# Reordering the front stage: first products ahead of the parameter tile, squares kept together, later products ahead of late turns

## The chip, the cores and the metric

The kernel runs on one core of a Trainium2 chip. The metric is the device time of one execution in microseconds (us); lower is better. A median over several executions is given, and one execution was profiled. The engines are called PE (matrix multiply), DVE (vector), ACT (scalar activation), POOL and SP (here only an issuer of DMAs). Each engine works through its own list of instructions in order and waits on semaphores for the others.

## The reference

The whole program is two transformer-like blocks on 512 latent rows and 256 context rows of width 1024: a state-space mixer, attention, two mixture-of-experts layers, and a second block with a gated recurrence, pooling, sparse attention and a feed-forward part. The change touches only how the first block begins:

```
silu_c, silu_cc = silu(c), silu(c_ctx)
mods_l = silu_c  @ ada_w[0] + ada_b[0]        # shift, scale, gate ... of the latent rows
mods_c = silu_cc @ ada_w[0] + ada_b[0]        # the same for the context rows
h_lat = rmsnorm(x,   norm1_w[0]) * (1 + sc1l) + sh1l
h_ctx = rmsnorm(ctx, norm1_w[0]) * (1 + sc1c) + sh1c
o_ctx, o_lat = ssd_mixer(h_ctx, h_lat, ...)   # begins with h @ in_w
```

## The kernel before

The function `prologue` (the front stage) makes `h` in transposed form, split into a high and a low part (`hh`, `hl`), for the projection stage `ssd_project` that follows. A stage ends when all engines have reached its end.

**Modulation chunks.** The shift and the scale are four chunks of 512 columns of `ada_w`, 2 MB each, in the order 0, 2, 1, 3: chunks 0 and 1 of the list give shift and scale of the first half of the features, chunks 2 and 3 of the list those of the second half. A chunk i goes through seven steps on three engines: `products(i)` on PE (L365 to L375; needs the chunk's ring slot and `copied` of the chunk before), `copy(i)` on ACT (L381), `sums(i)` on PE (L387; needs `filed` of the chunk before), `add(i)` of the bias on DVE (L394), `turn(i)` on PE (L401, four small transposes), `file(i)` on DVE (L412 and L416). The chunks share one PSUM bank for the products and one for sums and turns.

**Rows.** Four tiles of 128 latent rows and two of context rows arrive by DMA. ACT squares each (L688), DVE adds epsilon (L736), ACT takes the root (L712, L721), DVE inverts it (L738), and ACT (two tiles, L715) and DVE (four tiles, L752 and L757) scale the rows. PE then transposes them in 16 groups (`turn(n)`, L644): groups 0 to 3 are the latent rows of the first four feature blocks, 4 to 7 the context rows of the same blocks, 8 to 15 the same for the last four blocks. For each group ACT applies scale and shift out of PSUM (`leave(n)`, L695), POOL makes the high part (L631) and DVE the low part (`lows(n)`, L744). `leave(0)` waits for `filed` of two chunks, `leave(8)` for `filed` of four; `turn(n)` reuses the PSUM bank of group n - 4, `leave(n)` the buffer of group n - 4 when its low part is made.

**Parameter tiles.** 384 rows of small parameters are gathered and transposed: the first 128 by L651 (needs the small DMAs that ACT issues) and DVE's L747, the other 256 by L670 (needs `rest_in`, 13 DMAs that SP issues at L596 and L597) and DVE's L764.

**Fillers.** `keep_busy(pe, env, 7, n)` (L311) issues n matrix multiplies whose result nobody reads; each shows as two instructions.

**The ring.** 2 MB chunks of weights are loaded by SP into three slots in order (L184); the load of chunk k waits until chunk k - 3 has been used. Chunks 0 to 3 are the modulation chunks, chunk 4 (256 KB) and chunk 5 (2 MB) belong to the projection. POOL cuts chunk 4 into parts ahead of group 8 (`cut_ahead`, L151 and L134). SP issues in this order: chunk 0, four latent tiles, chunk 1, two context tiles, chunk 2, the 13 DMAs of `rest`, then chunks 3 to 6 as they come free.

Of the kernel before, what the change touches and what calls it, by code (L numbers as in the profile page):

```python
# [12 lines left out]
ACT = mybir.ActivationFunctionType  # L13
AX = mybir.AxisListType

P = 128
# [28 lines left out]
SLOTS = 3  # L45
# [262 lines left out]
def keep_busy(pe, env, bank, n):  # L308

    for _ in range(n):  # L310
        pe.matmul(env.ps[:, bank, 2 * P:4 * P], env.ident[:], env.ident[:].unsqueeze(1).broadcast_to([P, 2, P]), start=True, stop=True,  # L311
                  skip_group_check=True)
# [233 lines left out]
def prologue(env, base, hT):  # L546
# [3 lines left out]
    nc, ins, ps, ring = env.nc, env.ins, env.ps, env.ring_  # L550
# [4 lines left out]
    with Stage(env, base) as st:  # L555
# [26 lines left out]
        @block.sync  # L582
        def _(sp):
            def rows_to(i):
                sp.dma_start(x[:, i, :], env.xin[i]).then_inc(x_in[min(i, NL)], 16)

            ring.load_to(sp, 1)
            for i in range(NL):
                rows_to(i)
            ring.load_to(sp, 2)  # L590
            for i in range(NL, NT):
                rows_to(i)
            ring.load_to(sp, SLOTS)
            sp.wait_ge(clear_s, 1)
            for lines, t, r, k in rest:
                sp.dma_start(rows[r:r + k, t, :], lines).then_inc(rest_in, 16)  # L596
            sp.dma_start(env.dtb[:], ins["ssd_dt_bias"].rearrange("a b c -> a (b c)").partition_broadcast(P)).then_inc(rest_in, 16)  # L597
            ring.load_to(sp, len(ring.ends) + SLOTS)
            sp.wait_ge(rest_in, 16 * (len(rest) + 1))
# [33 lines left out]
        @block.tensor  # L633
        def _(pe):
            def turn(n):
                o, m, u, k = groups[n]
                if n >= 4:
                    pe.wait_ge(out, n - 3)
                if u == 0:
                    pe.wait_ge(scaled_a, 2)  # L640
                pe.wait_ge(scaled_v, 2 * u + 2)
                for j in range(o // P, (o + m) // P):
                    a = j * P - o
                    tr = pe.transpose(ps[:, n % 4, a:a + P], x[:, j, k * P:(k + 1) * P], env.ident[:])  # L644
                tr.then_inc(turned, 1)

            pe.wait_ge(ident_s, 1)
            pe.wait_ge(given_in, 32)
            pe.transpose(ps[:, 6, 0:16], given, env.ident[0:16, 0:16]).then_inc(given_turned, 1)
            pe.wait_ge(first_in, 16 * len(first))  # L650
            pe.transpose(ps[:, 0, 0:P], rows[:, 0, :], env.ident[:]).then_inc(params_turned, 1)  # L651
            keep_busy(pe, env, 7, 3)
            mod.products(pe, 0, at[0])
            mod.sums(pe, 0)
            mod.turn(pe, 0)
            for n in range(4):
                turn(n)
            keep_busy(pe, env, 7, 6)
            mod.products(pe, 1, at[1])
            mod.sums(pe, 1)  # L660
            keep_busy(pe, env, 7, 1)
            mod.turn(pe, 1)
            for n in range(4, 8):
                turn(n)
            keep_busy(pe, env, 7, 2)
            mod.products(pe, 2, at[2])
            mod.sums(pe, 2)
            pe.wait_ge(rest_in, 16 * (len(rest) + 1))
            for t in range(1, tiles):
                tr = pe.transpose(ps[:, 6, (t + 1) * P:(t + 2) * P], rows[:, t, :], env.ident[:])  # L670
            tr.then_inc(params_turned, 1)
            mod.turn(pe, 2)
            for n in range(8, 12):
                turn(n)
            keep_busy(pe, env, 7, 4)
            mod.products(pe, 3, at[3])
            mod.sums(pe, 3)
            keep_busy(pe, env, 7, 1)
            mod.turn(pe, 3)
            for n in range(12, len(groups)):  # L680
                turn(n)
            keep_busy(pe, env, 7, 9)

        @block.scalar
        def _(act):
# [17 lines left out]
            for v in range(2):  # L703
                act.activation(env.cond[:, :, v], ps[:, 6, 8 * v:8 * v + 8], ACT.Silu)
            act.drain().then_inc(cond_s, 1)
            for i in range(NL):
                act.wait_ge(x_in[i], 16)
                square(i)
                if i == 0:
                    mod.copy(act, 0)  # L710
            act.wait_ge(eps_in, 1)
            act.activation(rstd[:, 0:NL], ss[:, 0:NL], ACT.Sqrt).then_inc(rooted, 1)  # L712
# [9 lines left out]
            act.wait_ge(mod.filed, 2)  # L722
            for n in range(8):
                leave(n)
                if n == 5:
                    mod.copy(act, 2)
            mod.copy(act, 3)
            act.wait_ge(mod.filed, 4)
# [4 lines left out]
        def _(dve):  # L733
# [21 lines left out]
            inverse_roots(NL, NT, 1)  # L755
            for i in range(NL, NT):
                dve.tensor_scalar(x[:, i, :], x[:, i, :], rstd[:, i:i + 1], None, ALU.mult).then_inc(scaled_v, 1)  # L757
            for n in range(6):
                lows(n)
            mod.add(dve, 2)  # L760
            for n in range(6, 8):
                lows(n)
            dve.wait_ge(params_turned, 2)
            dve.tensor_copy(env.cols[:, P:tiles * P], ps[:, 6, 2 * P:(tiles + 1) * P])  # L764
            mod.file(dve, 2)
            mod.add(dve, 3)
            mod.file(dve, 3)
            for n in range(8, len(groups)):
                lows(n)


def products(pe, out, x, y, start, stop):
# [3776 lines left out]
```

## Time and profile before

| | |
|---|---|
| median of 3 executions | 3340.61 us (3337.88 to 3342.04) |
| the profiled execution | 3340.2 us |
| its span, first to last instruction | 3338.2 us |
| PE busy | 3144.3 us, 94% of the span |
| DVE, ACT, POOL busy | 1357.4, 966.9, 846.8 us |
| mean granted TensorE clock | 0.982 |
| first matrix multiply of the projection stage | 66.44 us after the span's start |

The front stage is the first 66.4 us, 2% of the span. The 2.0 us between the span and the execution's time lie outside the instructions. Views of the trace give a start, a duration (us), an engine, a source line, an operation with output <- input, a count, and in brackets how long the engine stood idle before and which instruction ended that.

### The profile page before, as it was taken

How to read it: one execution, taken by the hardware profiler on the slowest of the kernel's cores; microseconds unless marked ns; L12 is line 12 of the kernel's file. 1: busy time of each engine (PE TensorE's matmuls, PEld its weight loads, DVE VectorE, ACT ScalarE, POOL GpSimd, SP SyncE). 2: the span in 40 equal slices, each digit the busy share in tenths (PEclk: the TensorE clock that was granted, in tenths of full speed). 3: DMA queues.
4: the chain of work that ended last, by engine and by line, in shares of the span. 5: the costliest groups of instructions: out<-in, count | busy, mean ns of one | idle time of the engine just before them, and what ended most of it. 6: DMA issues, size and time to landing. Idle time of an engine off the chain costs nothing. (4 is left out here: it accounts for less than half of the span.)

```text
span 3338.2 us, 42309 instructions
## 1 busy us (share of the span) xinstructions
PE 3144.3 (94%) x16972; PEld 2038.6 (61%) x16972; DVE 1357.4 (41%) x2164; ACT 966.9 (29%) x2175; POOL 846.8 (25%) x595
## 2 busy tenths in 40 slices
PE   6999999999879999999899799998999999899998
PEld 4778887778633333347687333333877646678887
DVE  2128876884321111115774221213627843433321
ACT  3111225763212221214463101011343321432211
POOL 4433333860001111032401000000433103334442
PEclk9999999999989999999999899999999999999999
DMA  6444455433299999974204999998223134132240
GB/s 221 165 168 139 158 172 189 166 133 114 106 375 403 395 403 394 402 284 158 100 2 164 392 421 421 421 421 345 68 81 117 67 114 145 55 128 101 76 143 28
DMA packets 271965, 697.24 MB, mean 209 GB/s; under 512 B 15936, under 2 KB 62876, under 8 KB 269468
## 3 DMA queue, kind: packets, MB, share of 16 engines
q1 hardware_dynamic: 263516, 672.44, 52.7%
q0 software_dynamic: 6528, 16.78, 1.9%
q10 hardware_dynamic: 1728, 5.33, 0.4%
q8 instruction: 135, 2.21, 0.3%
q14 instruction: 58, 0.48, 0.0%
HBM read 647.30 MB, written 47.22 MB: 208 GB/s over the span
## 5 line engine op out<-in xcount | busy, mean ns | idle before, releaser
L777 PE MATMUL ps<-h_parts,weights_high 128*128 128x512 f32 (+3 forms) x2560 | 737.2, 373 | 4.2 <-PEq L267 4.0
L134 POOL TENSOR_TENSOR weights_low<-ring,weights_high 128x1024 fp32r<-128x1024 f32 (+1 forms) x205 | 500.3, 2444 | 683.0 <-ACT weights_high L127 671.6
L777 PEld LDWEIGHTS ps<-h_parts,weights_high 128*128 128x128 f32 (+2 forms) x2560 | 460.7, 187 | 108.6 <-issue 17.2
L777 PE MATMUL ps<-h_parts,weights_low 128*128 128x512 f32 (+2 forms) x1280 | 475.2, 371 | 0.0
L2451 PE MATMUL ps<-area 128*64 128x512 f32 (+1 forms) x1728 | 298.6, 595 | 0.2
L777 PEld LDWEIGHTS ps<-h_parts,weights_low 128*128 128x128 f32 (+1 forms) x1280 | 239.8, 187 | 45.8
L2451 PEld LDWEIGHTS ps<-area 128*64 128x64 f32 (+1 forms) x1728 | 87.9, 123 | 195.2 <-issue 195.2
L127 ACT ACTIVATE weights_high<-ring 128x1024 fp32r<-128x1024 f32 x133 | 138.8, 1053 | 233.8 <-PE ps L777 215.0
L2666 PE MATMUL ps<-area 128*64 128x512 f32 x832 | 188.3, 605 | 14.5 <-ACT area L2757 7.0
L777 PE MATMUL ps<-weights_high,h_parts 128*128 128x512 f32 x608 | 196.1, 398 | 0.5 <-DVE h_parts L3766 0.5
L1242 DVE SCALAR_TENSOR_TENSOR area<-area,param_columns 128x772 f32<-128x772 f32 x128 | 184.2, 1439 | 9.6
L128 POOL CAST weights_high<-ring 128x1024 fp32r<-128x1024 f32 x50 | 53.4, 1067 | 378.8 <-PE ps L777 245.8
L2666 PEld LDWEIGHTS ps<-area 128*64 128x64 f32 x832 | 69.2, 139 | 124.8 <-issue 123.0
L2438 POOL DMA_INDIRECT summed_rows<-area,picked_context_half_rows x16 | 23.0, 1436 | 452.6 <-DVE area L2587 423.2
L2451 PE MATMUL ps<-ring,area 128*32 128x512 f32 (+1 forms) x768 | 137.3, 595 | 0.1
L777 PEld LDWEIGHTS ps<-weights_high,h_parts 128*128 128x128 f32 x608 | 114.4, 188 | 34.3 <-issue 7.5
L777 PE MATMUL ps<-weights_high,y_parts 128*128 128x512 f32 x384 | 125.5, 399 | 0.0
L777 PE MATMUL ps<-weights_low,h_parts 128*128 128x512 f32 x304 | 119.9, 394 | 0.0
L311 PE MATMUL ps<-identity 128*128 128x256 f32 x478 | 117.2, 400 | 2.0 <-PEq L267 1.2
L2666 PE MATMUL ps<-ring,area 128*64 128x512 f32 x432 | 102.7, 622 | 14.6 <-DMA ring<-in_moe_w 5.5
L777 PE MATMUL ps<-weights_high,hidden_parts 128*128 128x512 f32 x352 | 110.6, 395 | 0.6 <-PEq L267 0.6
L2451 PE MATMUL ps<-weight_parts,area 128*64 128x512 f32 (+1 forms) x576 | 108.6, 606 | 2.5 <-ACT area L2540 2.5
(539 smaller groups left out, 4866.0 us busy)
## 6 DMA issues: line engine op xcount, KB each, us to landing
area<-in_moe_w SPq DMA_DIRECT2D x106, 2048.0 KB, 23.6
ring<-in_moe_w SPq DMA_DIRECT2D x51, 2048.0 KB, 24.0
weight_parts<-in_moe_w SPq DMA_DIRECT2D x34, 2048.0 KB, 24.5
ring<-in_ada_w SPq DMA_DIRECT2D x24, 2048.0 KB, 8.5
ring<-in_ssd_in_w SPq DMA_DIRECT2D x12, 2048.0 KB, 8.0
ring<-in_w_in SPq DMA_DIRECT2D x11, 2048.0 KB, 8.2
ring<-in_w_ffn_in SPq DMA_DIRECT2D x10, 2048.0 KB, 7.7
area<-x_dram SPq DMA_DIRECT2D x12, 1024.0 KB, 7.4
```

What stands on the lines that cost most here:

```text
L127: return eng.activation(hi, src, ACT.Copy)
L128: return eng.tensor_copy(hi, src)
L134: pool.tensor_tensor(lo, views[k][:, ks, cols], hi, ALU.subtract).then_inc(self.low_p, 1)
L311: pe.matmul(env.ps[:, bank, 2 * P:4 * P], env.ident[:], env.ident[:].unsqueeze(1).broadcast_to([P, 2, P]), start=True, stop=True, skip_gro ...
L777: mm = pe.matmul(out, a, b, start=start and n == 0, stop=stop and n == 2)
L1242: last = dve.scalar_tensor_tensor(c, pad[:, f % 2, j:j + width], col(env, "ssd_conv_w", j * 32 + f), c, ALU.mult, ALU.add)
L2438: pool.indirect_dma_start(out=halves, out_offset=at(env.spots_c, e), in_=yc[e % 2], in_offset=None, compute_op=ALU.add).then_inc(added, 16)
L2451: mm = pe.matmul(ps[i * n:(i + 1) * n, bank, :], x, w, start=first, stop=last, skip_group_check=True)
L2666: mm = pe.matmul(ps[i * L:(i + 1) * L, bank, :], x, w, start=first, stop=last, skip_group_check=True)
```

## The change

PE's order is rewritten: chunk 0's products and sums stand ahead of the first parameter tile; chunk 1's products stand ahead of the first group of turns and its sums between turns 1 and 2; chunk 2 and chunk 3 follow their turns with no filler between; the transposes of the other parameter tiles go behind chunk 3's turn. Of 26 fillers 14 are left. ACT loads the table for the root early by a one-element activation whose result is not used, copies chunk 0 behind the second square and chunk 2 one group earlier. DVE's bias sum and filing of chunk 2 stand among the low parts of the first half, and the copy of the parameter tiles behind the second low part of the second half. SP issues chunk 3 ahead of the 13 small DMAs.

```diff
@@ sync
-            ring.load_to(sp, SLOTS)
+            ring.load_to(sp, SLOTS + 1)
             sp.wait_ge(clear_s, 1)
             for lines, t, r, k in rest:
@@ tensor
+            mod.products(pe, 0, at[0])
+            mod.sums(pe, 0)
             pe.wait_ge(first_in, 16 * len(first))
             pe.transpose(ps[:, 0, 0:P], rows[:, 0, :], env.ident[:]).then_inc(params_turned, 1)
-            keep_busy(pe, env, 7, 3)
-            mod.products(pe, 0, at[0])
-            mod.sums(pe, 0)
             mod.turn(pe, 0)
-            for n in range(4):
+            keep_busy(pe, env, 7, 4)
+            mod.products(pe, 1, at[1])
+            for n in range(2):
                 turn(n)
-            keep_busy(pe, env, 7, 6)
-            mod.products(pe, 1, at[1])
             mod.sums(pe, 1)
-            keep_busy(pe, env, 7, 1)
+            for n in range(2, 4):
+                turn(n)
             mod.turn(pe, 1)
             for n in range(4, 8):
                 turn(n)
-            keep_busy(pe, env, 7, 2)
             mod.products(pe, 2, at[2])
             mod.sums(pe, 2)
+            mod.turn(pe, 2)
+            for n in range(8, 12):
+                turn(n)
+            mod.products(pe, 3, at[3])
+            mod.sums(pe, 3)
+            keep_busy(pe, env, 7, 1)
+            mod.turn(pe, 3)
             pe.wait_ge(rest_in, 16 * (len(rest) + 1))
             for t in range(1, tiles):
                 tr = pe.transpose(ps[:, 6, (t + 1) * P:(t + 2) * P], rows[:, t, :], env.ident[:])
             tr.then_inc(params_turned, 1)
-            mod.turn(pe, 2)
-            for n in range(8, 12):
-                turn(n)
-            keep_busy(pe, env, 7, 4)
-            mod.products(pe, 3, at[3])
-            mod.sums(pe, 3)
-            keep_busy(pe, env, 7, 1)
-            mod.turn(pe, 3)
@@ scalar
             act.drain().then_inc(cond_s, 1)
+            act.activation(junk[:, 0:1], env.cond[:, 0, 0:1], ACT.Sqrt, scale=0.0)
             for i in range(NL):
                 act.wait_ge(x_in[i], 16)
                 square(i)
-                if i == 0:
+                if i == 1:
                     mod.copy(act, 0)
...
-                if n == 5:
+                if n == 4:
                     mod.copy(act, 2)
@@ vector
-            for n in range(6):
+            for n in range(8):
                 lows(n)
-            mod.add(dve, 2)
-            for n in range(6, 8):
-                lows(n)
-            dve.wait_ge(params_turned, 2)
-            dve.tensor_copy(env.cols[:, P:tiles * P], ps[:, 6, 2 * P:(tiles + 1) * P])
-            mod.file(dve, 2)
+                if n == 4:
+                    mod.add(dve, 2)
+                if n == 6:
+                    mod.file(dve, 2)
             mod.add(dve, 3)
             mod.file(dve, 3)
             for n in range(8, len(groups)):
                 lows(n)
+                if n == 9:
+                    dve.wait_ge(params_turned, 2)
+                    dve.tensor_copy(env.cols[:, P:tiles * P], ps[:, 6, 2 * P:(tiles + 1) * P])
```

PE at the opening of the program, from the transpose of the conditions (L649) to chunk 1's products; L373 are products, L387 sums, L401 turns of a chunk, L311 fillers, L651 or L653 the parameter tile:

```order
 L649 MATMUL ps<-identity,area 128x16 [waits bank0_12,bank0_15]
-L651 MATMUL ps<-identity,area 128x128 [waits bank0_13]
-L311 MATMUL ps<-identity 128x256 x3
 L373 MATMUL ps<-ring,area 32x512 [waits slot0_landed,bank0_0]
 L373 MATMUL ps<-ring,area 32x512 x7
 L387 MATMUL ps<-area 2x512 [waits bank0_2]
+L653 MATMUL ps<-identity,area 128x128 [waits bank0_13]
 L401 MATMUL ps<-identity,area 128x2 [waits bank0_4]
 L401 MATMUL ps<-identity,area 128x2 x3
+L311 MATMUL ps<-identity 128x256 x4
+L373 MATMUL ps<-ring,area 32x512 [waits slot1_landed,bank0_2]
+L373 MATMUL ps<-ring,area 32x512 x7
```

Chunk 0's products now wait only for the conditions and their own ring slot, and chunk 1's stand ahead of the row transposes (L644) that they followed.

PE between the context turns of the first half (groups 4 to 7, waits bank0_25 and bank0_27) and the first turns of the second half (group 8); first before:

```order
L644 MATMUL ps<-identity,area 128x128 [waits bank0_25,bank0_27]
L644 MATMUL ps<-identity,area 128x128
L311 MATMUL ps<-identity 128x256 x2
L373 MATMUL ps<-ring,area 32x512 [waits slot2_landed,bank0_2]
L373 MATMUL ps<-ring,area 32x512 x7
L387 MATMUL ps<-area 2x512 [waits bank0_2,bank0_6]
L670 MATMUL ps<-identity,area 128x128 [waits bank0_14]
L670 MATMUL ps<-identity,area 128x128
L401 MATMUL ps<-identity,area 128x2 [waits bank0_4]
L401 MATMUL ps<-identity,area 128x2 x3
L644 MATMUL ps<-identity,area 128x128 [waits bank0_25,bank0_24,bank0_27]
```

and the same place after the change:

```order
L644 MATMUL ps<-identity,area 128x128 [waits bank0_25,bank0_27]
L644 MATMUL ps<-identity,area 128x128
L373 MATMUL ps<-ring,area 32x512 [waits slot2_landed,bank0_2]
L373 MATMUL ps<-ring,area 32x512 x7
L387 MATMUL ps<-area 2x512 [waits bank0_2,bank0_6]
L401 MATMUL ps<-identity,area 128x2 [waits bank0_4]
L401 MATMUL ps<-identity,area 128x2 x3
L644 MATMUL ps<-identity,area 128x128 [waits bank0_25,bank0_24,bank0_27]
```

The fillers and the two transposes of the parameter tiles are gone from here; the latter stand behind chunk 3's turn now.

ACT from the silu of the conditions to the scaling of the latent rows; its lines are numbered two or one lower after the change (L704 is L702, L688 is L686, L712 is L711, L715 is L714), L381 is the copy of a chunk:

```order
-L704 ACTIVATE conditions<-ps 128x8 [waits bank0_17]
-L704 ACTIVATE conditions<-ps 128x8
-L688 ACTIVATE area<-area 128x1024 [waits bank0_8]
 L381 ACTIVATE area<-ps 128x512 [waits mod_chunks_used]
-L688 ACTIVATE area<-area 128x1024 [waits bank0_9]
-L688 ACTIVATE area<-area 128x1024 [waits bank0_10]
-L688 ACTIVATE area<-area 128x1024 [waits bank0_11]
-L712 ACT_TABLE_LOAD
-L712 ACTIVATE area<-area 128x4 [waits bank0_21]
```

and after the change:

```order
L702 ACTIVATE conditions<-ps 128x8
L704 ACT_TABLE_LOAD
L704 ACTIVATE area<-conditions 128x1
L686 ACTIVATE area<-area 128x1024 [waits bank0_8]
L686 ACTIVATE area<-area 128x1024 [waits bank0_9]
L381 ACTIVATE area<-ps 128x512 [waits mod_chunks_used]
L686 ACTIVATE area<-area 128x1024 [waits bank0_10]
L686 ACTIVATE area<-area 128x1024 [waits bank0_11]
L711 ACTIVATE area<-area 128x4 [waits bank0_21]
```

The table load has moved ahead of the first square, and the copy of chunk 0 waits behind the second square and no longer behind the first.

## Rows read from the trace of the kernel before

**Rows 1.** Windows, 66 to 150 us: busy time per engine, clock, DMA share, GB/s.

```profile
66.00:150.00 84.00, 83.70 (x390) 64.16 (x390) 17.76 (x19) 13.20 (x21) 44.24 (x32) 1.00 0.47 164
```

**Rows 2.** Timeline of PE in the front stage: start, us, engine, instruction, count [idle before].

```profile
11.76 0.48 PE L651 MATMUL ps<-identity,area 128*128 128x128 f32 x1 [5.35 <-DMA area<-in_ssd_conv_w]
...
14.72 2.43 PE L373 MATMUL ps<-ring,area 128*32 128x512 f32 x16
17.88 1.02 PE L387 MATMUL ps<-area 128*2 128x512 f32 x2 [0.73 <-ACT area L381]
19.75 0.41 PE L401 MATMUL ps<-identity,area 2*128 2x2 f32 x4 [0.85 <-DVE area L394]
25.53 3.67 PE L644 MATMUL ps<-identity,area 128*128 128x128 f32 x16 [5.37 <-ACT area L715]
...
31.91 1.92 PE L373 MATMUL ps<-ring,area 128*32 128x512 f32 x16
...
40.03 1.94 PE L644 MATMUL ps<-identity,area 128*128 128x128 f32 x8 [3.19 <-DVE area L757]
41.77 1.69 PE L311 MATMUL ps<-identity 128*128 128x256 f32 x4
43.39 1.92 PE L373 MATMUL ps<-ring,area 128*32 128x512 f32 x16
...
48.25 1.97 PE L644 MATMUL ps<-identity,area 128*128 128x128 f32 x16
50.05 1.89 PE L311 MATMUL ps<-identity 128*128 128x256 f32 x8
...
60.63 5.51 PE L311 MATMUL ps<-identity 128*128 128x256 f32 x18
```

**Rows 3.** Timeline of ACT in the front stage.

```profile
6.81 1.28 ACT L704 ACT_TABLE_LOAD   x1 [6.81 <-issue]
8.10 0.25 ACT L704 ACTIVATE conditions<-ps 128x8 f32<-128x8 f32 x2
10.31 1.06 ACT L688 ACTIVATE area<-area 128x1024 f32<-128x1024 f32 x1 [1.97 <-DMA area<-in_x]
...
17.23 0.60 ACT L381 ACTIVATE area<-ps 128x512 f32<-128x512 f32 x1 [5.77 <-PE ps L373]
...
21.54 1.28 ACT L712 ACT_TABLE_LOAD   x1
...
23.28 2.19 ACT L715 ACTIVATE area<-area 128x1024 f32<-128x1024 f32 x2 [0.24 <-DVE area L738]
...
37.73 2.77 ACT L695 ACTIVATE area<-ps,modulation_columns 128x512 f32<-128x512 f32 x4
...
57.31 3.25 ACT L695 ACTIVATE area<-ps,modulation_columns 128x512 f32<-128x512 f32 x5 [2.85 <-DVEq L417]
```

**Rows 4.** Timeline of DVE in the front stage.

```profile
19.01 0.68 DVE L394 TENSOR_TENSOR area<-ps,area 2x512 f32<-2x512 f32 x1 [6.45 <-PE ps L387]
...
60.00 4.82 DVE L744 TENSOR_TENSOR h_parts<-area,h_parts 128x512 fp32r<-128x512 f32 x7 [0.51 <-POOL h_parts L631]
```

**Rows 5.** DMA views at issues 0.81, 1.3-2.3, 3.43, 22.18 us: size, us to landing.

```profile
ring<-in_ada_w SPq DMA_DIRECT2D x1, 2048.0 KB, 8.3
...
area<-in_x SPq DMA_DIRECT2D x2, 512.0 KB, 9.3
...
ring<-in_ada_w SPq DMA_DIRECT2D x1, 2048.0 KB, 15.7
...
ring<-in_ada_w SPq DMA_DIRECT2D x1, 2048.0 KB, 11.7
```

**Rows 6.** Timeline of SP: start, and how long the two issues took.

```profile
11.63 7.57 SPq L596 DMA_DIRECT2D area<-in_ssd_conv_w x2
```

**Rows 7.** Windows of 0.5 us; the granted clock is the third number from the end.

```profile
22.50:23.00 0.50, 0.00 (x0) 0.00 (x0) 0.00 (x0) 0.49 (x2) 0.00 (x0) 0.62 1.04 406
29.00:29.50 0.50, 0.50 (x3) 0.41 (x3) 0.00 (x0) 0.00 (x0) 0.00 (x0) 0.55 1.06 414
```

## Prediction

> **What bounds the kernel now.** I first looked at how far the front stage is a thing of its own. Right behind it PE is busy 83.70 of 84 us at the full clock level, with DMA at 0.47 [rows 1]: the projection is bound by PE, its loads wait for slots that PE frees, and so it starts as a block when the front ends. No step there waits for a fixed moment. I therefore take every microsecond by which the front ends earlier as one off the end, and the question is only when the front ends.
>
> Next I read the three engines' timelines and looked at each place for what came last. The front has two gates: the first `leave` at 37.73 and the ninth at 57.31 [rows 3]. After the ninth, four engines run a fixed tail (groups 8 to 15): DVE's last low part ends at 60.00 + 4.82 = 64.82 [rows 4], PE's nine fillers at 60.63 + 5.51 = 66.14 [rows 2], and the next stage begins 0.3 us later.
>
> Going back from 37.73: chunk 1's products run 31.91 to 33.83 and the chain copy, sums, add, turn, file and the context rows' root takes the 3.90 us from there to the gate. Products 1 stand behind turns 0 to 3 (25.53, after 5.37 us of waiting for ACT's scaling) and six fillers [rows 2]. The scaling ended at 23.28 + 2.19 = 25.47 and came late because ACT stood 5.77 us in front of copy 0 until 17.23, with three squares and a table load queued behind it [rows 3]; copy 0 waited for products 0 (14.72), which stood behind the parameter tile (11.76, itself after 5.35 us of waiting for a small DMA) and three fillers [rows 2]. Chunk 0 had landed at 0.81 + 8.3 = 9.1 [rows 5]. So some 5.6 us of waiting at the opening travel down the chain, and the turns ahead of products 1 add the rest.
>
> **The change part by part.** I lay the new order out with the durations of the old rows.
>
> Opening. Products 0 start at 9.1. The row took 2.43 us, starting at the low level, and 1.92 for the same work later [rows 2]; bounds are 1.92 and its double, 3.84, so they end by 11.0 to 12.9. Copy 0 now stands behind square 1. The first square began at 10.31; two tiles land 9.3 us (median) after issues at 1.3 and 1.9 [rows 5], so the second at about 11.5, and square 1 ends near 12.8. Copy 0 (0.60) ends at 13.5 either way. Sums 1.02, parameter transpose (0.48 at most), add 0.68 and turn 0.41 [rows 2, 4], and two smaller operations on DVE, the copy of the tile and the filing, at my estimate of 0.3 each, with gaps of 0.1: 16.6. The two remaining squares are done by then (13.5 and twice 1.25 make 16.0). Epsilon takes 0.3, root and inverse 0.46 (from the load's end at 22.82 to 23.28), the scaling 2.19 [rows 3]: it ends at 19.6, against 25.47.
>
> Table load. It leaves the path between squares and root, 1.28 us [rows 3]. I price this at zero: scaling at 19.6 or 20.9 is hidden by products 1 (below). At the new place ACT is free from 8.4 to 10.31 [rows 3]; 1.28 and a one-element activation of 0.2 end at 9.9, hidden by the tile's landing.
> On that the Trainium skill (ScalarE: Activation LUTs, section What ACT_TABLE_LOAD costs) speaks against the change: it gives each switch a drain of 1.38 us on top of 1.28, 2.66 in all. By that the first square would start at 11.2, everything to the turn of chunk 0 0.9 later, and the result would be 0.9 worse, 3327.4. The trace does not agree: the load at 6.81 is followed by its activation at 8.10, with no drain between [rows 3].
>
> Products 1. PE's turn 0 ends at 16.4; four fillers are eight instructions, 1.89 at the full level [rows 2] and 3.4 at 0.42 each (41.77, x4 in 1.69): ready at 18.3 to 19.8. Chunk 1 lands at 3.43 + 15.7 = 19.1 [rows 5]. So products 1 run from 19.2 to 19.8 on and end at 21.1 to 21.7, not 33.83. This is the main gain, 12.1 to 12.7 us, and its floor is now a DMA.
>
> First gate. Behind products 1 PE does turns 0 and 1 (1.0, by 1.97 for 16 [rows 2]), sums 1 (1.02; copy 1 was ready meanwhile), turns 2 and 3 (1.0, covering add), turn 1 (0.41); then file, epsilon and root, 0.95 (what the old 3.90 leaves after copy 0.60, sums, add, turn and gaps of 0.25): 4.4 us, 0.5 more than the old 3.90. The context rows (1 MB behind chunk 1; 4 MB moved between 9.1 and 19.1, so 0.4 MB per us) are there at 21.7 and their squares done by 25. The gate opens at 25.5 to 26.1; I take 25.9, a gain of 11.8.
>
> Between the gates, 19.58 us before. PE drops two fillers (1.69) and four (1.89) from the chain [rows 2]. The pair at 41.77 had a use: PE had stood 3.19 us waiting for the context rows (40.03), and turns and fillers ran at the low level, so that products 2 ran in 1.92 at the full one. Now products 2 follow the turns directly and I let them run low, +1.7. Gain 3.58 - 1.7 = 1.9; bounds 3.6 (full level) and 0. Copy 2 one group earlier on ACT costs groups 5 to 7 a wait for products 2, but group 8 needs chunk 3 far later. DVE's add 2 and file 2 keep pace: PE and ACT reach them after `lows(4)` and `lows(6)`.
>
> Transfers. SP's first small DMA of `rest` already waited 7 us at its issue [rows 6], until chunk 2 was handed on; chunk 3 takes that place. At 0.4 MB per us chunk 2 lands at 26.9, chunk 3 at about 32, the 13 small ones and chunk 4 behind it at 34 to 35. Products 3 need chunk 3 at 38, POOL chunk 4 after group 7 at 36 with 5 us to spare, PE the small ones at 43. I price the move at zero, and as a gain too: in the old order chunk 3 came at 22.18 + 11.7 = 33.9 [rows 5], early enough as well.
>
> Tail. The parameter copy (0.4) between `lows(9)` and `lows(10)` is covered by the 1.3 us between DVE's end and PE's. The fillers' own end varies with the clock: 18 instructions take 4.2 to 7.6 at 0.236 to 0.42 each, of which -1.3 (then DVE ends last) to +2.1 reach the end. Middle: 0.
>
> Sum: 11.8 + 1.9 = 13.7 us. The profiled execution took 3340.2, 0.4 below the median of the runs shown: **3326.5 us**.
>
> **The rivals.** *PE cools (gain mostly lost).* The granted clock fell to its lower level, 1.2 of 2.4 GHz, at about 22.6, with PE idle since 20.16, and rose at 29.45, with the turns running from 25.53 on [rows 2, 7]; those 16 turns took 3.67 instead of 1.97 [rows 2]. Twelve fillers are gone. At the low level throughout, chunk 0's sums cost +1.0, four fillers +1.5, products 1 +1.8, sums 1 +1.0, eight turns ahead of and eight around it +1.8: the first gate gains 4.7, not 11.8. Sums 2 and 3 (+2.0), turns 8 to 11 (+1.7), products 3 (+1.8) turn the 1.9 into -3.6. Total 1.1: 3339, no change. Half of it: 3333. Against it: PE has work through most of 9.1 to 25 now, as it had from 11.8 to 20.2 before, when products 0 sped up as they ran and the fall came only in the idle time behind. The Trainium skill (TensorE: Matmul & The Clock Gate, section HAM oscillation — how this bites in real kernels) tells of kernels that fall back to half rate in every idle gap; by that rule it would be the first of these cases.
>
> *Slower: the low level reaches the projection.* Place: the last nine fillers and the first matrix multiplies after them, where PE is the bound [rows 1]. Price: +2.1 for the fillers, then 0.5 us for each microsecond at the low level. With the front's gain down to 1.1 it is slower by over 0.2% (6.7 us) only if the level stays low for more than (6.7 + 1.1 - 2.1) / 0.5 = 11 us behind the front; 20 us would give 3346. Against it: in the one recovery shown the level rose while the turns and fillers still ran [rows 7].
>
> *The DMA queue.* If chunk 3 ahead of `rest` delays the small DMAs or chunk 4 beyond PE's and POOL's need, each microsecond past 40 (POOL) costs one. Landing at 46 would give 3333. It decides nothing below 5 us more than I reckon.
>
> *Hidden anyway.* If the projection's first loads, not the front, set its start, nothing is won: 3340. Chunk 5 would have to come after 52; its issue follows products 2 at 33, and a free 2 MB takes 5 to 8 us.
>
> **How the numbers follow.** Forecast (gain 11 to 17: all bounds at their best give 12.2 + 3.6 + 1.3 = 17.1) 0.64; partly cold PE or a late DMA (gain 6 to 11) 0.20; no change (gain under 6) 0.12; slower 0.04. The forecast's own range is 3323 to 3329; with the second case, and part of its end left out, the range is 3323 to 3333. 0.2% (6.7 us, up to 3333.9) is about what this measurement can tell from no change. Faster: 0.64 + 0.19 (a sliver of the second case falls short of 6.7), 0.83; same 0.13; slower 0.04.
>
> **What would show it.** Right: products 0 at about 9.1, first square unmoved at 10.3, table load at 8.4; products 1 within 1 us of 19.5; the first `leave` near 26 and the ninth near 43.5; the projection's first instruction near 52.7. Wrong: granted clock at the low level between 13 and 25; PE waiting for `rest_in` or POOL for chunk 4; DVE idle in front of a filing with low parts queued behind; or all of this in place and the later stages longer by the same amount.

## The result, and the profile after

The changed kernel took **3321.43 us** (median of 5, 3319.73 to 3329.34) beside 3340.06 (median of 5, 3337.88 to 3342.04): ratio **0.9948**, 95% interval 0.9935 to 0.9962 (the ratio on record; the two medians alone give 0.9944). It is faster, by 13 to 22 us by that interval, and 5.1 us faster than the forecast of 3326.5, 1.6 us below the range. Measured again with another 5 executions it took 3325.12, ratio 0.9959 (0.9947 to 0.9972), which is where the forecast stood (3326.5 / 3340.06 = 0.9959). So there are two questions: did the front stage do what was forecast, and where do 4 us between two measurements of one kernel come from?

PE's timeline in the front stage of the changed kernel, the same view as [rows 2] (a q behind an engine's name, as in PEq, means its instruction sequencer):

```profile
9.05 3.64 PE L373 MATMUL ps<-ring,area 128*32 128x512 f32 x16 [2.79 <-DMA ring<-in_ada_w]
13.39 1.87 PE L387 MATMUL ps<-area 128*2 128x512 f32 x2 [0.71 <-ACT area L381]
...
17.15 3.77 PE L311 MATMUL ps<-identity 128*128 128x256 f32 x8
20.85 1.92 PE L373 MATMUL ps<-ring,area 128*32 128x512 f32 x16
22.71 1.09 PE L644 MATMUL ps<-identity,area 128*128 128x128 f32 x8
...
29.30 1.06 PE L644 MATMUL ps<-identity,area 128*128 128x128 f32 x8 [3.19 <-DVE area L756]
30.30 1.92 PE L373 MATMUL ps<-ring,area 128*32 128x512 f32 x16
...
37.06 1.92 PE L373 MATMUL ps<-ring,area 128*32 128x512 f32 x16
...
45.82 5.17 PE L311 MATMUL ps<-identity 128*128 128x256 f32 x18
...
51.30 0.64 PE L777 MATMUL ps<-h_parts,weights_high 128*64 128x512 f32 x2 [0.30 <-PEq L267]
```

ACT's timeline, the same view as [rows 3]:

```profile
8.26 1.28 ACT L704 ACT_TABLE_LOAD   x1
9.56 0.20 ACT L704 ACTIVATE area<-conditions 128x1 f32<-128x1 f32 x1
10.23 1.06 ACT L686 ACTIVATE area<-area 128x1024 f32<-128x1024 f32 x1 [0.47 <-DMA area<-in_x]
...
18.20 2.19 ACT L714 ACTIVATE area<-area 128x1024 f32<-128x1024 f32 x2 [0.24 <-DVE area L737]
...
27.00 2.77 ACT L693 ACTIVATE area<-ps,modulation_columns 128x512 f32<-128x512 f32 x4
...
42.50 3.24 ACT L693 ACTIVATE area<-ps,modulation_columns 128x512 f32<-128x512 f32 x5 [2.86 <-DVEq L417]
```

The shape is the forecast one. Products 0 start with chunk 0's landing; the table load is over before the first latent tile; the scaling ends at 20.4, hidden by products 1; the first `leave` comes at 27.00 (37.73 before, 25.9 forecast), the ninth at 42.50 (57.31; 43.6), the projection at 51.30 (66.44; 52.74). The front gained 15.14 us, 13.7 forecast.

One thing differs: up to about 20.8 us PE's work takes nearly twice as long as the same work behind it (products 0 3.64 against 1.92 for products 1, sums 0 1.87 against 1.02), so PE ran at the lower level there. The clock column does not show it, here in the window of the fillers:

```profile
17.00:20.50 3.50, 3.50 (x11) 2.65 (x10) 1.93 (x5) 2.40 (x3) 0.00 (x0) 1.00 1.04 418
```

In all 14 profiles it reads 1.00 up to its first fall. Ahead of that fall the level is therefore read from durations in this document, behind it from the column.

The span fell by 18.6 (3338.2 to 3319.6), more than the front gained. The missing 3.5 us are behind the front. Windows of the kernel before, cut at the projection's start and around its attention stage (the first numbers are the length and PE's busy time):

```profile
66.40:1485.00 1418.60, 1376.17 (x7828) 846.75 (x7830) 580.73 (x857) 417.07 (x1151) 400.78 (x336) 0.99 0.66 244
1485.00:1780.00 295.00, 276.94 (x2612) 223.75 (x2608) 199.48 (x356) 148.96 (x304) 60.37 (x46) 0.99 0.24 85
1780.00:3338.20 1558.20, 1451.89 (x6344) 944.65 (x6344) 558.21 (x917) 376.48 (x680) 365.46 (x166) 0.98 0.51 199
```

and of the changed kernel at the same instructions, within 0.3 us:

```profile
51.30:1469.50 1418.20, 1378.29 (x7828) 848.27 (x7830) 580.24 (x857) 417.18 (x1151) 401.23 (x336) 0.99 0.66 244
1469.50:1761.00 291.50, 276.91 (x2612) 223.71 (x2608) 197.12 (x356) 148.99 (x304) 60.39 (x46) 0.99 0.24 86
1761.00:3319.60 1558.60, 1450.44 (x6340) 944.92 (x6344) 557.91 (x916) 376.47 (x680) 365.58 (x166) 0.98 0.51 198
```

PE does the same 276.9 us of work in the middle stretch and idles 18.1 us in one and 14.6 in the other. The waits there say for whom; first before, then after (total, times, longest):

```profile
PE ps L3358 <- DVE area L3454: 10.3, 15, 2.3
```

```profile
PE ps L3358 <- DVE area L3454: 7.2, 15, 1.8
```

L3358 and L3454 are the scores and a PSUM copy of attention, code that the change does not touch. Is this 3.1 us chance, or does it come with the change? That is what the first runs were for.

### The profile page after: what moved, and what is told of

It reads as the page before. It is cut to its first block and busy times, and to the rows that moved or that the text cites. A ratio compares the mean times of both kernels' runs of the same rounds, so it can differ in the third digit from the quotient of the medians.

```text
span 3319.6 us, 42258 instructions
## 1 busy us (share of the span) xinstructions
PE 3139.0 (95%) x16944; PEld 2033.6 (61%) x16948; DVE 1354.1 (41%) x2164; ACT 967.1 (29%) x2176; POOL 846.9 (26%) x595
## 5 line engine op out<-in xcount | busy, mean ns | idle before, releaser
L2666 PE MATMUL ps<-area 128*64 128x512 f32 x832 | 188.0, 604 | 16.1 <-ACT area L2757 7.0
L311 PE MATMUL ps<-identity 128*128 128x256 f32 x454 | 112.3, 404 | 2.0 <-PEq L267 1.2
```

The source lines that it names most:

```text
L2666: mm = pe.matmul(ps[i * L:(i + 1) * L, bank, :], x, w, start=first, stop=last, skip_group_check=True)
```

## The experiments

Twelve runs, two of them of unaltered kernels, each with one profile and some timed executions beside the kernel before. A profile shows where each gate of the front stood and what it waited for, while the medians of five executions of one kernel lie up to 4 us apart; most verdicts below rest on the gates. The table gives them all. "Rest" is the span less the projection's start.

| run | first leave | ninth leave | projection | rest | profiled us | ratio (95%) |
|---|---|---|---|---|---|---|
| before | 37.73 | 57.31 | 66.44 | 3271.8 | 3340.2 | 1 |
| changed | 27.00 | 42.50 | 51.30 | 3268.3 | 3321.64 | 0.9948 (0.9935, 0.9962) |
| after_again | 26.76 | 42.25 | 50.95 | 3273.6 | 3326.57 | 0.9959 (0.9947, 0.9972) |
| before_again | 38.26 | 57.93 | 67.07 | 3269.6 | 3338.77 | 1.0 (0.9991, 1.0009) |
| delay | 27.68 | 45.77 | 68.73 | 3267.9 | 3338.6 | 1.0 (0.9991, 1.0008) |
| middle_fillers | 25.60 | 45.33 | 53.16 | 3269.9 | 3325.18 | 0.9965 (0.9952, 0.9978) |
| old_opening | 28.54 | 46.62 | 54.45 | 3267.8 | 3324.2 | 0.9958 (0.9941, 0.9974) |
| late_products1 | 28.91 | 46.27 | 55.23 | 3271.7 | 3328.93 | 0.9956 (0.9939, 0.9972) |
| no_opening_filler | 28.19 | 46.99 | 55.52 | 3264.0 | 3321.56 | 0.9958 (0.9942, 0.9975) |
| no_early_table | 27.16 | 46.81 | 55.29 | 3264.1 | 3321.45 | 0.9955 (0.9938, 0.9972) |
| warm_gap | 25.34 | 42.45 | 50.91 | 3274.0 | 3326.89 | 0.9947 (0.9934, 0.9961) |
| warm_throughout | 25.44 | 40.93 | 48.77 | 3267.4 | 3318.19 | 0.9953 (0.9939, 0.9966) |
| old_sp | 25.63 | 45.30 | 53.79 | 3270.5 | 3326.36 | 0.9967 (0.9953, 0.998) |
| short_end | 25.55 | 42.52 | 50.35 | 3267.4 | 3319.78 | 0.9951 (0.9935, 0.9966) |

### The same kernels again, and the front pushed back

Two runs repeat the changed kernel and the kernel before with no edit. The third keeps the new order and pushes the projection back:

```diff
-            keep_busy(pe, env, 7, 9)
+            keep_busy(pe, env, 7, 9 + 32)
```

**after_again.** 

> The changed kernel once more, unaltered. Theory 1 (all of the gain is made in the front stage; the 3.4 us beyond the front's 15.1 are the chance pace of the expert layers' weight transfers): gates at 27.0 and 42.5 and the projection at 51.3 again within 0.3 us, the later stages longer or shorter by some us than in the first profile; median between 3320 and 3327. Theory 2 (the later stages gain something too, always): the stretch from 1485 to 1780 us of the kernel before is again about 3.8 us shorter, median 3320 to 3322.

**before_again.** 

> The kernel before once more, unaltered: a ratio of 1.000 and its interval, which is what this measurement can tell from no change. Theory 1: its first expert layer varies by some us between profiles as well, so that its projection starts at 66.4 again and the time behind it differs from 3271.8 us by 1 to 5. Theory 2: the time behind the projection's start is 3271.8 us again within 1 us.

**delay.** 

> The changed kernel with 32 more fillers at the front's end, 15.1 us at 0.47 each: the new order, with the projection starting when it did before, at 66.4. Theory 1: time as before, 3340 within 3, ratio 0.999 to 1.001. Theory 2 (the later gain belongs to the new program): 3336 to 3337, ratio 0.999 or less. A third, that the gain depends on when the later loads start, also gives 3340, but with the later stages as long as in the kernel before in the profile.

The rest was 3273.6 in the second profile of the changed kernel, the longer of the two by 5.3, and 3269.6 in the second of the kernel before, the shorter by 2.2. Theory 2, by which the later stages always gain, does not fit that. The second profile of the changed kernel, cut as above:

```profile
50.95:1469.23 1418.28, 1376.91 (x7828) 846.14 (x7830) 580.10 (x857) 416.34 (x1151) 400.64 (x336) 0.99 0.66 244
1469.23:1762.78 293.55, 276.94 (x2612) 223.78 (x2608) 198.68 (x356) 148.96 (x304) 60.16 (x46) 0.99 0.24 86
1762.78:3324.50 1561.72, 1455.60 (x6340) 946.55 (x6344) 556.86 (x916) 376.25 (x680) 366.69 (x166) 0.97 0.51 198
```

The third run alone does not part the theories. Its projection starts at 68.73, 2.3 later than in the kernel before (its ninth leave came 3.3 late, see below), and that adds 0.0007 to what either theory gives: 1.0007 and 0.9997, both inside its interval (0.9991 to 1.0008). All executions on record tell more: 56 of the kernel before average 3338.2, ten of the changed kernel 3323.8. That is 14.4 less, where the fronts of their profiles lie 15.1 to 16.1 apart; a further gain of 3.5 behind the front would have made it 18.6 or more. Over the 14 profiles the rest lies between 3264.0 and 3274.0, mean 3269.1; in the three whose projection starts after 66 the mean is 3269.8, in the other eleven 3269.0. So theory 1 holds as far as these runs can tell: the change gains what the front gains, and the rest moves by up to 10 us between profiles whatever the front does.

One thing in my expectations was wrong: I put the moving stretch down to weight transfers of the expert layers. The first pair of profiles shows it in attention, in PE's waits for DVE, but that is the smaller part. Cut exactly at the end of the multiplies ahead of attention and at the start of the projection multiplies behind it, the stretch ahead of attention took 1416.3 to 1420.2 over the 14 profiles, attention 290.4 to 294.1 (294.1 and 292.9 in the kernel before, 290.4 to 293.1 in the others), and the stretch behind it 1553.5 to 1561.7. Between the two profiles of the changed kernel 3.1 of the 5.3 us lie in that last stretch: PE was busy 5.2 us longer there with the same number of instructions, at a granted clock of 0.97 instead of 0.98, while its waits for the expert layers' weights came to 23.3 and 23.1. The executions of delay point the same way: the seven with a mean clock of 0.983 to 0.985 took 3331.8 to 3338.6, the five at 0.981 took 3340.7 to 3344.8 (less cleanly in the other kernels). So the clock in the later stages goes with the movement. What lowers it, and why DVE is sooner or later in attention, I did not pursue.

### What the fillers in the middle hid or cost

```diff
+            keep_busy(pe, env, 7, 2)
             mod.products(pe, 2, at[2])
...
+            keep_busy(pe, env, 7, 4)
             mod.products(pe, 3, at[3])
```

**middle_fillers.** 

> The changed kernel with the two fillers ahead of products 2 and the four ahead of products 3 put back. The step of the prediction that was off (1.9 us between the gates, 4.1 measured) took products 2 at the low level. Theory 1 (PE stays at the high level, so the fillers were pure delay): the ninth leave comes 2.8 us later, at 45.3, six fillers at 0.47; time up by 2.8. Rival (the fillers lay in waiting time): ninth leave at 42.5 to 43.5.

The ninth leave came at 45.33 as theory 1 said, but not by its sum: the first leave was 1.4 earlier than in the changed kernel and the way from first to ninth 4.2 longer. PE's timeline of this run shows why:

```profile
27.90 1.06 PE L644 MATMUL ps<-identity,area 128*128 128x128 f32 x8 [3.19 <-DVE area L758]
28.80 1.60 PE L311 MATMUL ps<-identity 128*128 128x256 f32 x4
30.33 2.99 PE L373 MATMUL ps<-ring,area 128*32 128x512 f32 x16
...
38.07 1.89 PE L311 MATMUL ps<-identity 128*128 128x256 f32 x8
```

Turns ran in 1.06, the fillers behind them slowed down and products 2 took 2.99: the clock fell here during the fillers, though PE was at work:

```profile
29.00:29.50 0.50, 0.50 (x3) 0.39 (x2) 0.50 (x1) 0.43 (x1) 0.50 (x2) 0.61 1.06 414
```

The fillers cost their time, since nothing waits behind them, but a single run does not give their price, because the clock's level is not the same in every run. That became the question.

### Undoing one part at a time

Products 0 and sums 0 behind the parameter tile and three fillers again; turns 0 to 3 ahead of products 1 again; no fillers ahead of products 1; no early table load:

```diff
+            pe.wait_ge(first_in, 16 * len(first))
+            pe.transpose(ps[:, 0, 0:P], rows[:, 0, :], env.ident[:]).then_inc(params_turned, 1)
+            keep_busy(pe, env, 7, 3)
             mod.products(pe, 0, at[0])
             mod.sums(pe, 0)
-            pe.wait_ge(first_in, 16 * len(first))
-            pe.transpose(ps[:, 0, 0:P], rows[:, 0, :], env.ident[:]).then_inc(params_turned, 1)
```

```diff
             keep_busy(pe, env, 7, 4)
-            mod.products(pe, 1, at[1])
-            for n in range(2):
+            for n in range(4):
                 turn(n)
+            mod.products(pe, 1, at[1])
             mod.sums(pe, 1)
-            for n in range(2, 4):
-                turn(n)
```

```diff
-            keep_busy(pe, env, 7, 4)
             mod.products(pe, 1, at[1])
```

```diff
-            act.activation(junk[:, 0:1], env.cond[:, 0, 0:1], ACT.Sqrt, scale=0.0)
```

**old_opening.** 

> The changed kernel with products 0 behind the parameter tile and three fillers again, all else new. By the prediction's chain: products 0 at 14.7, sums 0 to 18.9, turn 0 at 20, scaling to 24.4 (no table load on the way), products 1 from 22 to 24, first leave 29 to 30 instead of 27.0: the opening alone is worth 2 to 3 us. Rival (products 1 ahead of the turns does it all, the opening is hidden under chunk 1's landing): first leave within 1 us of 27.0.

**late_products1.** 

> The changed kernel with turns 0 to 3 ahead of products 1 again (without the six fillers between), all else new. By the prediction's chain: turns from 20.4 to 22.5 or 24 by the clock level, products 1 from then on, copy, sums, add, turn and the rest 3.9 behind: first leave at 28.3 to 30. Rival (the order of turns and products 1 is worth nothing, the gain was the fillers'): first leave within 0.7 us of 27.0.

**no_opening_filler.** 

> The changed kernel without the four fillers ahead of products 1. They ran from 17.15 to 20.9 at the low level and held products 1 up by 1.5 us past chunk 1's landing at 19.3. Theory 1 (the fillers are needed only for the clock): products 1 start at 19.3 but run low, 3.6 instead of 1.9, and the first leave is at 27.0 to 28.5. Rival (pure delay): products 1 in 1.9, first leave at 25.5.

**no_early_table.** 

> The changed kernel without the one-element root activation, so that the table is loaded between the squares and the root again. The prediction priced the move at zero: scaling ends 1.3 later, at 21.7, still ahead of products 1's end, first leave unchanged within 0.3 us of its clock case. Rival (the load is on the path): first leave 1.3 later, at 28.3.

The old opening gives the first leave at 28.54, 1.5 behind the changed kernel and 0.5 below what I expected: products 1 began at 22.39 instead of 20.85. Turns ahead of products 1 give 28.91, 1.9 behind. Neither alone is the 10.7 us of the first gate. The six fillers between turn 3 and products 1 are out in both; putting them and both old orders back together was not run, so how the remaining 7.3 us split is not measured. The single differences do not simply add, because one part hides another. In old_opening the scaling ended at 21.51 + 2.19 = 23.70, after products 1 had begun (22.39). With the turns ahead of them as well, products 1 would have had to wait for it, then for four turns (1.97 to 3.67, [rows 2]) and six fillers (2.98): by this estimate they would start at 28.6 to 30.4, 6 to 8 us later.

Without the opening's fillers products 1 did start at the landing, and ran low, as theory 1 had it. The first leave came at 28.19, 1.2 later than with the fillers: they held products 1 up and still paid.

```profile
19.57 3.64 PE L373 MATMUL ps<-ring,area 128*32 128x512 f32 x16 [2.74 <-DMA ring<-in_ada_w]
```

The early table load is worth nothing at the first gate: 27.16 without it, within 0.2. ACT loads at 15.96 and the root follows at 17.89, when DVE has added epsilon, so the load lies in ACT's own wait:

```profile
15.96 1.28 ACT L710 ACT_TABLE_LOAD   x1
17.89 0.21 ACT L710 ACTIVATE area<-area 128x4 f32<-128x4 f32 x1 [0.65 <-DVE area L734]
```

But that run's ninth leave came at 46.81, 4.3 behind the changed kernel's, with PE's order the same. PE's rows and the clock (third number from the end) of that run; the first window lies in PE's wait:

```profile
29.46 1.94 PE L644 MATMUL ps<-identity,area 128*128 128x128 f32 x8 [3.19 <-DVE area L755]
31.33 3.57 PE L373 MATMUL ps<-ring,area 128*32 128x512 f32 x16
...
37.85 3.47 PE L644 MATMUL ps<-identity,area 128*128 128x128 f32 x16
```

```profile
27.50:28.00 0.50, 0.00 (x0) 0.00 (x0) 0.46 (x1) 0.50 (x2) 0.02 (x1) 0.87 1.03 401
30.00:33.00 3.00, 3.00 (x15) 1.39 (x17) 3.00 (x4) 0.57 (x1) 2.62 (x3) 0.50 0.97 290
```

The clock was at the lower level, 1.2 GHz, where in the first profile of the changed kernel it stayed at 2.4 from 27 to 40:

```profile
27.00:40.00 13.00, 8.30 (x63) 3.97 (x64) 8.33 (x13) 5.91 (x11) 8.65 (x10) 1.00 0.91 319
```

Six runs have one order of PE up to products 2. Turns 4 to 7 and products 2 ran at the full level in the two profiles of the changed kernel; in delay, no_early_table and old_sp turns took 1.94 and products 2 3.57 to 3.64; in short_end the level fell between the two (products 2 in 3.43). Same instructions, same 3.19 us of waiting, different outcomes.

The other runs with this wait add to that. Of the twelve profiles in which PE stands these 3.19 us, the clock fell inside the wait in seven (both of the kernel before, delay, old_opening, late_products1, no_early_table, old_sp), within 1.3 us behind it in three (middle_fillers, no_opening_filler, short_end), and not before 44 us in two, the profiles of the changed kernel. The late ninth leaves of old_opening, late_products1 and no_opening_filler are this too. No kernel shows both outcomes, so whether the level is lost by chance of the execution or by something in each kernel is not shown.

### Filling PE's wait, and the rest of the opening

```diff
             mod.turn(pe, 1)
+            keep_busy(pe, env, 7, 6)
             for n in range(4, 8):
```

**warm_gap.** 

> The changed kernel with six fillers behind chunk 1's turn, where PE stood 3.19 us waiting for the context rows. Six at 0.47 are 2.8 us and fit. Theory 1 (the spread of the ninth leave, 42.3 to 46.8 with the same order, is the clock falling in that wait in some executions and not in others): level held through turns 4 to 7 and products 2 (1.06 and 1.92 us) in this profile, ninth leave 15.5 us behind the first. Rival (the level falls whatever PE does there): turns 1.9, products 2 3.6, ninth leave 18 or more behind the first, and fillers at the low level push turns 4 to 7 back by up to 2.

and the same with more fillers at the opening and fewer at the end:

```diff
+            keep_busy(pe, env, 7, 3)
             mod.products(pe, 0, at[0])
...
-            keep_busy(pe, env, 7, 4)
+            keep_busy(pe, env, 7, 3)
             mod.products(pe, 1, at[1])
...
             mod.turn(pe, 1)
+            keep_busy(pe, env, 7, 6)
...
+            keep_busy(pe, env, 7, 2)
             for n in range(12, len(groups)):
                 turn(n)
-            keep_busy(pe, env, 7, 9)
+            keep_busy(pe, env, 7, 7)
```

**warm_throughout.** 

> As the run before, and three fillers ahead of products 0 (PE idle 6.3 to 9.05 there), three instead of four ahead of products 1, two ahead of turns 12 to 15, seven instead of nine at the end. Theory 1 (what is left of the clock's cost is at the opening): products 0 in at most 2.7 us, sums 0 in 1.0, products 1 at 19.3, first leave 25.4 to 25.8, ninth 15.5 later at 41, projection at 49 to 49.7. Rival: products 0 late by the fillers, or products 1 no sooner because chunk 1 lands at 19.1 to 19.5 anyway and the rest was hidden: first leave 26.5 to 27.

The fillers fit into the wait: the first leave was not delayed in either run (25.34, 25.44), and 0.41 us of the wait is left. In warm_gap turns 4 to 7 took 1.06 and products 2 1.92, as theory 1 said, and so they did in warm_throughout: no fall in the filled wait in two of two. But in warm_gap the level fell later and turns 8 to 11 took 3.51, so the ninth leave was 17.1 behind the first and not 15.5. Theory 1 was too narrow: this wait is one place where the level can be lost, not the only one. In warm_throughout it was held to the end:

```profile
12.00:48.00 36.00, 27.84 (x165) 15.21 (x161) 18.43 (x35) 19.93 (x34) 14.68 (x18) 1.00 0.92 344
```

```profile
9.19 3.28 PE L373 MATMUL ps<-ring,area 128*32 128x512 f32 x16
13.44 1.02 PE L387 MATMUL ps<-area 128*2 128x512 f32 x2 [0.97 <-ACT area L381]
...
19.29 1.92 PE L373 MATMUL ps<-ring,area 128*32 128x512 f32 x16 [1.70 <-DMA ring<-in_ada_w]
...
27.75 1.06 PE L644 MATMUL ps<-identity,area 128*128 128x128 f32 x8 [0.41 <-DVE area L759]
28.74 1.92 PE L373 MATMUL ps<-ring,area 128*32 128x512 f32 x16
```

Products 1 wait 1.70 us for chunk 1 now, the floor that the prediction named. The projection starts at 48.77, 2.5 earlier than in the first profile of the changed kernel and 2.2 earlier than in the second; 1.0 of that is made behind the ninth leave. Products 0 took 3.28, not the 2.7 I gave them. In time (3322.04, ratio 0.9953) this is not to be told from the changed kernel: either interval reaches some 4.5 us to each side.

### The transfers, and the last fillers

SP's edit undone, and, in another kernel, the last fillers shortened:

```diff
-            ring.load_to(sp, SLOTS + 1)
+            ring.load_to(sp, SLOTS)
```

```diff
-            keep_busy(pe, env, 7, 9)
+            keep_busy(pe, env, 7, 5)
```

**old_sp.** 

> The changed kernel with chunk 3 behind the thirteen small DMAs again. The prediction priced this edit at zero: first leave at 26.7 to 27.7, products 3 not waiting for their chunk (SP gets to it at 22, it lands by 34, products 3 come at 37 to 41). Rival (the early issue keeps products 3 on time): PE waits for the ring slot ahead of products 3 and the ninth leave is later than 43 with the level held, or than 47 without.

**short_end.** 

> The changed kernel with five instead of nine fillers at the front's end. With nine, PE ended 0.99 us after DVE's last low part in the first profile of the changed kernel. Theory 1: DVE ends the stage now, the projection starts 0.5 to 1.0 earlier relative to the ninth leave (7.8 to 8.3 instead of 8.8). Rival (the fillers hold the level for the projection): its first matrix multiplies run low and the time behind the start grows by 1 to 2 us.

In old_sp chunk 3 was issued at 22 and took 12.0 us, so it was there at 34; products 3 followed the turns at 39.72 with no wait. No gate gains by the edit; the first leave, 25.63, was even below the range that I gave, since the opening's sums ran at the full level (1.02, not 1.87). Its late ninth leave (45.30) is the clock's, as the row shows:

```profile
29.80 3.59 PE L373 MATMUL ps<-ring,area 128*32 128x512 f32 x16
```

With five fillers the projection starts 7.83 behind the ninth leave, 8.80 in the changed kernel, and its first multiplies run as fast:

```profile
50.35 0.65 PE L777 MATMUL ps<-h_parts,weights_high 128*64 128x512 f32 x2 [2.39 <-PEq L267]
50.84 0.39 PE L777 MATMUL ps<-h_parts,weights_low 128*64 128x512 f32 x1
```

The low parts on DVE end this stage now, as theory 1 said. But the 1.0 us is not the price of four fillers. In old_opening and in middle_fillers the nine fillers ran at the full level, and the projection came 7.83 behind the ninth leave there too:

```profile
48.44 4.05 PE L311 MATMUL ps<-identity 128*128 128x256 f32 x18
53.16 0.66 PE L779 MATMUL ps<-h_parts,weights_high 128*64 128x512 f32 x2 [0.67 <-PEq L267]
```

In the profiles whose clock fell during the last turns the nine took 4.84 to 5.57 and the distance was 8.5 to 9.1. In short_end the level held to the end, so what five fillers save at the low level it does not show.

## Why the prediction was too slow

**The chain of the front was right.** Copy 0 gates the opening, products 1 wait for chunk 1 or the fillers, the first and the ninth leave are the two gates, and the front's gain is that of the whole as far as the runs can tell (14.4 over all executions, 15.1 to 16.1 between the profiled fronts). The transfers and the table load were priced at zero and move no gate. The rivals of the DMA queue and of the hidden gain did not come true: neither PE nor POOL waited for the small transfers or chunk 4, and the projection's first multiply waited 0.30 for PE's sequencer and for no load.

**The failed step is the sum: "The profiled execution took 3340.2", with its rest carried over as if it were fixed, and a range made of the front's bounds alone.** The forecast is 52.7 of front, 3271.8 of rest and 2.0 outside. The profiled execution of the changed kernel has 51.3, 3268.3 and 2.0. Of the 5.1 us between forecast and median, 3.5 are the rest, 1.4 the front, and 0.2 lie between the profiled execution and the median. The rest of that one execution before was 2.6 above the mean of 14, and moves by 10 us in all. A range with that in it would have reached to 3318 or so and held both measurements. That the second profile took 3326.57, almost the forecast to the digit, is luck: its front was 1.8 shorter than forecast and its rest 1.8 longer.

**Inside the front some terms were mis-sized, and partly cancel.** The first gate was 1.1 late (27.00 for 25.9): sums 0 took 1.87 instead of 1.02, and the four fillers 3.77, above the 3.4 that I had as their upper bound, so that products 1 began at 20.85, past the 19.8 I allowed. Between the gates it took 15.5 instead of 17.7; the gain of 4.1 is above the 3.6 that I called the bound. Products 2 ran in 1.92, not at the low level that I let them have (1.7), and turns 4 to 7 in 1.06 for 1.94, a gain that the sum does not have (0.7). The dropped fillers gave 0.2 less than their durations. The stage's end came 0.3 sooner after the ninth leave.

**The rival "PE cools" was half true.** Its sign, the low level between 13 and 25, was there by the durations up to 20.8. In the first profile it cost about 1.5 us in the opening (27.00 against 25.34 to 25.63 in the runs whose sums 0 took 1.02) and nothing between the gates; in delay, no_early_table and old_sp 2.6 to 4.2 us between the gates. With PE's order unchanged the projection starts at 50.95, 51.30, 53.79 and 55.29. My 52.7 is in the middle: the forecast was an average of two cases that I took for one. Its slow products 2 were no bad guess: in eight of the ten profiles of the new order with that wait unfilled they took 2.91 to 3.64, and the changed kernel's own two profiles are the exceptions. The Trainium skill (TensorE: Matmul & The Clock Gate, section HAM oscillation — how this bites in real kernels) tells of a kernel whose clock fell in every one of its waits of some 3 to 5 us. The traces agree in part, since the one wait of 3.19 us ended at the lower level in seven of twelve profiles, was followed by a fall in three and by none in two. The Trainium skill (TensorE: Matmul & The Clock Gate, section What's actually happening) says that the point of change varies, by 500 ns either way, because the monitor's window does not restart with the kernel. In the two profiles of the kernel before the first fall came at 22.6 [rows 7] and 23.3, which fits; with the new order it came at 44.7 in the first profile of the changed kernel and at 27.9 in no_early_table, and whether so small a shift decides between such outcomes no run shows.

One price of another rival is added up wrongly: by the terms of "Slower", 20 us at the low level give 3340.2 - 1.1 + 2.1 + 10 = 3351, not 3346.

**The table load.** The trace of the changed kernel shows the load at 8.26 and the next activation at 9.56, and the first square at 10.23, not 11.2. The drain that the Trainium skill gives (ScalarE: Activation LUTs, section What ACT_TABLE_LOAD costs) is not seen here either, and nothing was lost.

What stays open: why attention's waits for DVE and the clock in the later stages differ between executions, and which of the falls of the clock a filler prevents for certain.

## What to carry to other kernels

Measure how much the untouched part of a program moves between executions before summing against one of them: here a front edit worth 11 to 16 us stands beside a rest that moves by 10, and that belongs into the range. Judge a small edit by the gates in several profiles, compared where the clock's level is the same (27.00, 26.76 and 27.16 at the first gate here), and let repeated timings say only whether the whole agrees. Warm-up work is free only inside a wait that is longer than it: in the 3.19 us of waiting for the context rows it cost nothing. Elsewhere its delay must be weighed: ahead of products 1 it ran at the low level and held them up, and without it the first gate came 1.2 us later still.

## What the runs showed of the hardware that was not expected

With one and the same order of PE's instructions the granted clock was at 2.4 GHz from 27 to 40 us in one execution and at 1.2 from 30 to 33 in one of another kernel, which lacks one instruction on ACT, and 16 products took 1.92 or 3.57 us by that. In middle_fillers it fell while PE was executing fillers (28.80 to 30.40) behind a wait, not in the wait. Ahead of the first fall the clock column reads 1.00 even where 16 products take 3.64 us, as they do at the lower level.
